# The experts' rows split in two halves of one 128-column stationary operand, two weight passes in place of three, and two of twelve weight pieces multiplied in plain fp32

### What does this kernel compute?

```python
def hier_moe(h, w_group, b_group, w_router, b_router, w_gate, w_up, w_down):
    ...
    def expert_block(args):
        tok, e = args
        xb = x_pad[tok]
        a = jax.nn.silu(xb @ w_gate[e]) * (xb @ w_up[e])
        return a @ w_down[e]
    ...
    y_rows = y_rows.reshape(n_rows, D) * row_w[:, None].astype(y_rows.dtype)
    y = jax.ops.segment_sum(y_rows, row_tok, num_segments=N + 1)[:N]
```

### What does the change do?

The hi half and the lo half of the 64 rows stand side by side as one stationary operand of 128 columns (`xt_pair`, `he_pair`). Each weight piece goes through twice, hi and lo, so 2 matmuls of 128 stationary columns stand for 3 of 64, and the product lo times lo is computed too. The result has 128 partitions, and its two halves have to be added: for gate and up each PSUM bank is copied to SBUF and multiplied with a 128 x 64 matrix `fold` in plain fp32, which adds the halves and transposes at once (the transposes of before drop out); for the outputs ScalarE copies the lower half of the bank to `y_low` and VectorE adds it. The gate weight is applied to the up part on its way out of PSUM. Pieces 8 and 9 (the first two of down) are not split: they are multiplied from `e_raw` in plain fp32 with the 64 unsplit rows, beside 64 zero columns. Pieces 10 and 11 have hi and lo buffers of their own, so five of each. `fin_gain` is loaded after the experts. In the order of work, ScalarE and VectorE split pieces 10, 11 and the next expert's 0 to 2 ahead of the outputs.

```diff
@@ -129,21 +129,21 @@
...
-        e_hi = [at(f"e_hi{r}", [P, 2048], 48 + 8 * r, F32R) for r in range(3)]
-        e_lo = [at(f"e_lo{r}", [P, 2048], 72 + 8 * r, F32R) for r in range(3)]
+        e_hi = [at(f"e_hi{r}", [P, 2048], (48, 56, 64, 128, 182)[r], F32R) for r in range(5)]
+        e_lo = [at(f"e_lo{r}", [P, 2048], (72, 80, 88, 174, 190)[r], F32R) for r in range(5)]
-        xt_hi = at("xt_hi", [P, KT, BLOCK], 112, F32R)
-        xt_lo = at("xt_lo", [P, KT, BLOCK], 116, F32R)
-        he_g = at("he_g", [BLOCK, F], 120)
-        he = at("he", [BLOCK, F], 122)
-        he_hi = at("he_hi", [P, FT, BLOCK], 124, F32R)
-        he_lo = at("he_lo", [P, FT, BLOCK], 125, F32R)
+        xt_pair = at("xt_pair", [P, KT, 2 * BLOCK], 112, F32R)
+        gu_sb = at("gu_sb", [P, 2, F], 120)
+        he = at("he", [P, FT, 2 * BLOCK], 124)
+        he_pair = at("he_pair", [P, FT, 2 * BLOCK], 126, F32R)
+        y_low = [at(f"y_low{r}", [BLOCK, 512], 168 + 2 * r) for r in range(2)]
+        he_g = at("he_g", [P, FT, BLOCK], 172)
-        fin_gain = at("fin_gain", [P, D], 174)
+        fin_gain = at("fin_gain", [P, D], 80)
...
@@ -327,6 +330,10 @@
+        RAW_ONLY = (8, 9)
+        SPLIT = [r for r in range(12) if r not in RAW_ONLY]
+        NS = len(SPLIT)
+        SLOT = {r: r % 3 if r < 8 else r - 7 for r in SPLIT}
...
@@ -433,10 +440,17 @@
                     dst = e_raw[r % 6][:, :]
                 sp.dma_start(dst, src).then_inc(e_land[r % 6], 16)
 
+            def raw_read(b, r):
+
+                if r in RAW_ONLY:
+                    sp.wait_ge(e_used, b * 12 + (r + 1))
+                else:
+                    sp.wait_ge(e_lo_done, b * NS + (SPLIT.index(r) + 1))
+
             def expert(b, e):
 
                 for r in range(12):
-                    sp.wait_ge(e_lo_done, b * 12 + (r - 5))
+                    raw_read(b if r >= 6 else b - 1, (r - 6) % 12)
                     expert_piece(e, r)
 
             def store_rows(t):
...
@@ -466,6 +480,7 @@
                     with sp.If(n_more > b):
                         expert(b + NE, sp.value_load(more_i[0:1, bass.ds(b, 1)], min_val=0, max_val=NE - 1))
             sp.wait_ge(experts_done, 1)
+            sp.dma_start(fin_gain[:, :], final_norm_g.rearrange("(a d) -> a d", a=1).to_broadcast([P, D])).then_inc(fg_land, 16)
             for t in range(TT):
                 sp.dma_start(y_back[t][:, :, :],
                              y_rows.rearrange("(k t p) d -> t p k d", k=2, p=P)[t]).then_inc(back_land[t], 16)
...
@@ -917,62 +937,70 @@
                                        xg[:, k:D:KT], ident[0:BLOCK, 0:BLOCK])
                 ins.then_inc(xg_turned, 1)
-            def passes(o, x_hi, x_lo, w_hi_, w_lo_, start, stop):
-
-                pe.matmul(o, x_hi, w_hi_, start=start, stop=False)
-                pe.matmul(o, x_hi, w_lo_, start=False, stop=False)
-                return pe.matmul(o, x_lo, w_hi_, start=False, stop=stop)
-
-            def gate_up(b):
-                pe.wait_ge(xg_out, b * 2 + 2)
-                for r in range(8):
+            def gate_up(b, pieces):
+                for r in pieces:
                     u, q = r // 4, r % 4
-                    pe.wait_ge(e_lo_done, b * 12 + (r + 1))
+                    pe.wait_ge(e_lo_done, b * NS + (SPLIT.index(r) + 1))
+                    if r == 0:
+                        pe.wait_ge(xg_out, b * 2 + 2)
                     for k in range(4):
                         c = slice(512 * k, 512 * k + 512)
-                        ins = passes(psx[u][0:BLOCK, :], xt_hi[:, 4 * q + k, :], xt_lo[:, 4 * q + k, :],
-                                     e_hi[r % 3][:, c], e_lo[r % 3][:, c], q == 0 and k == 0, q == 3 and k == 3)
+                        pair = xt_pair[:, 4 * q + k, :]
+                        pe.matmul(psx[u][:, :], pair, e_hi[SLOT[r]][:, c], start=(q == 0 and k == 0), stop=False)
+                        ins = pe.matmul(psx[u][:, :], pair, e_lo[SLOT[r]][:, c], start=False, stop=(q == 3 and k == 3))
                     ins.then_inc(e_used, 1)
+            def folded(b, u, out_, sem_):
+
+                wait_alone(pe, out_, b + 1, route_consts, 2)
+                for f in range(FT):
+                    ins = pe.matmul(psx[u][:, BLOCK * f:BLOCK * f + BLOCK], gu_sb[:, u, P * f:P * f + P], fold[:, :],
+                                    start=True, stop=True)
+                ins.then_inc(sem_, 1)
+
             def down(b):
                 wait_alone(pe, he_done, b + 1, consts, 2)
-                for f in range(FT):
-                    ins = pe.transpose(psx[0][:, BLOCK * f:BLOCK * f + BLOCK], he[:, P * f:P * f + P], ident[0:BLOCK, 0:BLOCK])
-                ins.then_inc(he_turned, 1)
                 if not (isinstance(b, int) and b == 0):
-
-                    pe.wait_ge(y_out_a, b * 2)
-                    pe.wait_ge(y_out_d, b * 2)
-                pe.wait_ge(he_split_a, b + 1)
-                pe.wait_ge(he_split_d, b + 1)
+                    pe.wait_ge(y_out, b * 4)
                 for f in range(FT):
                     r = 8 + f
-                    pe.wait_ge(e_lo_done, b * 12 + (r + 1))
+                    if r in RAW_ONLY:
+                        pe.wait_ge(e_land[r % 6], b * 32 + (r // 6 + 1) * 16)
+                    else:
+                        pe.wait_ge(he_split_d, b + 1)
+                        pe.wait_ge(e_lo_done, b * NS + (SPLIT.index(r) + 1))
                     for m in range(4):
                         c = slice(512 * m, 512 * m + 512)
-                        ins = passes(psd[m][0:BLOCK, :], he_hi[:, f, :], he_lo[:, f, :], e_hi[r % 3][:, c],
-                                     e_lo[r % 3][:, c], f == 0, f == FT - 1)
+                        if r in RAW_ONLY:
+                            ins = pe.matmul(psd[m][:, :], he[:, f, :], e_raw[r % 6][:, c], start=(f == 0), stop=False)
+                        else:
+                            pe.matmul(psd[m][:, :], he_pair[:, f, :], e_hi[SLOT[r]][:, c], start=False, stop=False)
+                            ins = pe.matmul(psd[m][:, :], he_pair[:, f, :], e_lo[SLOT[r]][:, c], start=False,
+                                            stop=(f == FT - 1))
                     ins.then_inc(e_used, 1)
+            def expert(b, ahead):
+                gate_up(b, range(6))
+                folded(b, 0, gate_out, gate_folded)
+                gate_up(b, range(6, 8))
+                if ahead:
+                    turn_rows(b + 1)
+                folded(b, 1, up_out, up_folded)
+                down(b)
+
+            pe.wait_ge(xg_zero, 2)
             turn_rows(0)
-            gate_up(0)
-            turn_rows(1)
-            down(0)
-            with pe.Fori(1, NE - 1) as b:
-                gate_up(b)
-                turn_rows(b + 1)
-                down(b)
-            gate_up(NE - 1)
-            down(NE - 1)
+            with pe.Fori(0, NE - 1) as b:
+                expert(b, True)
+            expert(NE - 1, False)
             pe.wait_ge(more_done, 1)
             n_more = pe.value_load(more_i[0:1, MAX_MORE:MAX_MORE + 1], min_val=0, max_val=MAX_MORE)
             with pe.If(n_more > 0):
                 with pe.Fori(0, MAX_MORE) as b:
                     with pe.If(n_more > b):
                         turn_rows(b + NE)
-                        gate_up(b + NE)
-                        down(b + NE)
+                        expert(b + NE, False)
         @block.scalar
         def _(act):
@@ -1256,9 +1284,20 @@
             def e_split(b, r):
                 act.wait_ge(e_land[r % 6], b * 32 + (r // 6 + 1) * 16)
-                if not (isinstance(b, int) and b == 0 and r < 3):
+                first_ = isinstance(b, int) and b == 0
+                if r in (10, 11):
+                    if first_:
+                        act.wait_ge(slot_land, 32)
+                        act.wait_ge(more_done, 1)
+                        for k in range(2):
+                            act.wait_ge(h_store[k], 16 * TT // 2)
+                    else:
+                        act.wait_ge(e_used, b * 12 + (r - 11))
+                elif r >= 3:
                     act.wait_ge(e_used, b * 12 + (r - 2))
-                act.activation(e_hi[r % 3][:, :], e_raw[r % 6][:, :], ACT.Copy).then_inc(e_hi_done, 1)
+                elif not first_:
+                    act.wait_ge(e_used, b * 12 + ((6, 7, 5)[r] - 11))
+                act.activation(e_hi[SLOT[r]][:, :], e_raw[r % 6][:, :], ACT.Copy).then_inc(e_hi_done, 1)
             for t in range(TT):
                 act.wait_ge(r_done, t + 1)
@@ -1278,32 +1317,37 @@
                 act.wait_ge(xg_turned, b + 1)
                 for k in range(2):
-                    act.activation(xt_hi[:, 8 * k:8 * k + 8, :], psx[2 + k][:, :].rearrange("p (k s) -> p k s", k=8),
+                    act.activation(xt_pair[:, 8 * k:8 * k + 8, 0:BLOCK], psx[2 + k][:, :].rearrange("p (k s) -> p k s", k=8),
                                    ACT.Copy).then_inc(xt_high, 1)
```

(115 more changed lines are left out.)

### What does the profiler show before the change?

The page is one execution under the profiler, slowest core; times in us unless marked ns, Lnnn a source line. Parts: engine busy times, 40 slices in busy tenths (PEclk is TensorE's granted clock), DMA queues, the critical chain, the costliest instruction groups (busy, mean ns, idle before and its releaser), DMA issues.

```text
span 2838.0 us, 33668 instructions
## 1 busy us (share of the span) xinstructions
PE 2599.9 (92%) x12293; PEld 1870.0 (66%) x12293; DVE 1638.8 (58%) x1672; ACT 1383.9 (49%) x1405; POOL 262.3 (9%) x178
## 2 busy tenths in 40 slices
PE   7999999899989999999975999999999999999991
PEld 6888688577868899958863555555555555555551
DVE  4322676633242344432244777778777777777775
ACT  4222423532222234432232777677777777767771
POOL 0000000000000000000001221122111122111212
PEclk8999999999989999999986999999999999999995
DMA  4333133014222246513234889899999898989974
GB/s 168 96 96 96 48 101 91 14 36 161 97 103 98 90 141 181 167 23 109 96 148 173 319 331 343 333 341 329 340 335 345 334 343 324 341 333 335 343 294 183
DMA packets 138933, 580.28 MB, mean 204 GB/s; under 512 B 21370, under 2 KB 23680, under 8 KB 83712
## 3 DMA queue, kind: packets, MB, share of 16 engines
q1 hardware_dynamic: 133504, 562.80, 55.5%
q0 software_dynamic: 5376, 16.81, 1.9%
HBM read 571.10 MB, written 25.23 MB: 210 GB/s over the span
## 4 chain that ended last, share of the span: by engine, by line
PE 76%; DVE 9%; ACT 6%; issue 5%; DMA 2%; POOL 0%; ACTq 0%; DVEq 0%; POOLq 0%; SPq 0%
PE psd L618 39%; PE psx L922 5%; PE psx L924 5%; PE psx L923 5%; PE psd L922 5%; PE psd L924 5%; PE psd L923 5%; DVE e_lo L1694 3%; ACT e_hi L1261 2%; ACT L1261 1%; PE psd L866 1%; ACT y_sb L1302 1%; DMA xg<-h_rows,take_idx 1%; PE psx L847 1%; DVE he L1785 1%
## 5 line engine op out<-in xcount | busy, mean ns | idle before, releaser
L1694 DVE TENSOR_TENSOR e_lo<-e_raw,e_hi 128x2048 fp32r<-128x2048 f32 x384 | 871.7, 2290 | 240.2 <-ACT e_hi L1261 237.7
L1261 ACT ACTIVATE e_hi<-e_raw 128x2048 fp32r<-128x2048 f32 x384 | 728.5, 1913 | 239.7 <-PE psd L924 151.3
L1339 DVE TENSOR_TENSOR w_lo<-w_raw,w_hi 128x1024 fp32r<-128x1024 f32 (+1 forms) x240 | 290.9, 1213 | 660.9 <-ACT w_hi L988 660.9
L988 ACT ACTIVATE w_hi<-w_raw 128x1024 fp32r<-128x1024 f32 (+1 forms) x240 | 252.0, 1050 | 779.6 <-PE psd L618 779.6
L922 PE MATMUL psx<-e_hi,xt_hi 128*64 128x512 f32 x1024 | 403.4, 394 | 14.6 <-DVE e_lo L1694 12.6
L924 PE MATMUL psx<-e_hi,xt_lo 128*64 128x512 f32 x1024 | 403.2, 394 | 0.0
L923 PE MATMUL psx<-e_lo,xt_hi 128*64 128x512 f32 x1024 | 403.2, 394 | 0.0
L618 PE MATMUL psd<-w_hi,act_hi 128*128 128x512 f32 (+1 forms) x832 | 321.0, 386 | 6.0 <-DVE act_lo L1400 2.0
L618 PE MATMUL psd<-w_hi,act_lo 128*128 128x512 f32 (+1 forms) x832 | 320.3, 385 | 0.0
L618 PE MATMUL psd<-w_lo,act_hi 128*128 128x512 f32 (+1 forms) x832 | 320.3, 385 | 0.0
L922 PE MATMUL psd<-e_hi,he_hi 128*64 128x512 f32 x512 | 220.9, 431 | 35.6 <-DVE he_lo L1787 34.6
(11 more groups left out here) (300 smaller groups left out, 3194.8 us busy)
## 6 DMA issues: line engine op xcount, KB each, us to landing
e_raw<-in_w_gate_dram SPq DMA_DIRECT2D x128, 1024.0 KB, 7.9
e_raw<-in_w_up_dram SPq DMA_DIRECT2D x128, 1024.0 KB, 4.8
e_raw<-in_w_down_dram SPq DMA_DIRECT2D x128, 1024.0 KB, 5.7
w_raw<-in_w_in_dram SPq DMA_DIRECT2D x72, 512.0 KB, 3.6
w_raw<-in_w_ckv_dram SPq DMA_DIRECT2D x64, 512.0 KB, 3.6
w_raw<-in_w_out_dram SPq DMA_DIRECT2D x32, 512.0 KB, 3.6
w_raw<-in_w_cq_dram SPq DMA_DIRECT2D x32, 512.0 KB, 3.6
w_raw<-in_w_co_dram SPq DMA_DIRECT2D x32, 512.0 KB, 3.6
```

Of the source, the lines that this page charges most:

```text
L988: act.activation(w_hi[j % 2][:, :, 0:w], w_raw[j % 4][:, :, 0:w], ACT.Copy).then_inc(hi_done, 1)
L1261: act.activation(e_hi[r % 3][:, :], e_raw[r % 6][:, :], ACT.Copy).then_inc(e_hi_done, 1)
L1339: dve.tensor_tensor(w_lo[j % 2][:, :, 0:w], w_raw[j % 4][:, :, 0:w], w_hi[j % 2][:, :, 0:w].bitcast(F32), ALU.subtract).then_inc(lo_done, 1)
L1694: dve.tensor_tensor(e_lo[r % 3][:, :], e_raw[r % 6][:, :], e_hi[r % 3][:, :].bitcast(F32), ALU.subtract).then_inc(e_lo_done, 1)
```

### How long did it take before?

| what | value |
|---|---|
| median of 3 runs | 2832.73 us (2831.27 to 2835.03) |
| the profiled execution, its span | 2838.0 us |
| TensorE matmul busy | 2599.9 us (92%) |
| VectorE busy | 1638.8 us (58%) |
| ScalarE busy | 1383.9 us (49%) |
| chain that ended last, by engine | PE 76%, DVE 9%, ACT 6% |
| VectorE split e_lo (L1694), 384 pieces | 871.7 us, 2290 ns each |
| ScalarE split e_hi (L1261), 384 pieces | 728.5 us, 1913 ns each |
| expert matmuls into psx (L922, L923, L924) | 1024 each, 394 ns mean |
| expert matmuls into psd (L922, L923, L924) | 512 each, 431, 423 and 424 ns mean |

### What did the forecast say?

VectorE and ScalarE's loop was to bound each expert: 28.6 us of VectorE work plus waits of 1.5, 2.5 and 5 us, 37.6 us, 38.2 with clock loss. Times 31, +14 us, plus 3 at the end: 2850 us, 2798 to 2910.

### What happened to the run time?

Run time went down by 1.6%.

The kernel after takes 2786.95 us (median of 4 runs, 2783.73 to 2792.58) against 2832.23 us before (four runs here, three of them in the table above): a ratio of 0.9836, 95% interval 0.9824 to 0.9848, so 1.6% less, clear of the noise. The profiled execution's span is 2790.7 us.

A forecast was written before the change was run, and what follows sets the result against it.

The forecast's parts named there:

- ScalarE's table load of 1.28 us ... must pass: In each new expert, VectorE waits for ScalarE's table load and the 1.9 us split of piece 3: 2.5 us.
- an expert takes 37.76 us: Period of the kernel before, from one pair of output slices to the next, with TensorE setting the pace.
- the forecast's own 38.2 us: Average expert period of the kernel after: 37.6 us, raised because some experts lose one or two microseconds to reduced clock.
- the clock term: TensorE's pause before piece 3 brings reduced clock; some experts lose one or two microseconds, so 38.2 us on average, not 37.6.
- the loop of ScalarE and VectorE: Sets the new expert's pace: 28.6 us of VectorE work plus waits of 1.5, 2.5 and 5 us, 37.6 us.
- the pause before piece 3: In each new expert TensorE idles some 5 us before piece 3.
- DMA doesn't bind: The DMA share of 0.91 in the kernel before would allow 34.4 us an expert, below the forecast 37.6 us.
- TensorE is off the pace: In the new experts TensorE needs 31 to 33 us with transposes and folds, and no longer sets the pace.
- VectorE's work: Per new expert: ten splits, 22.9 us, and up copy, rows, product, its split and four additions, about 5.7 us: 28.6 us.
- The plain fp32 matmuls: In down of each new expert: 8 plain fp32 matmuls at 0.9 to 1.2 us, 7 to 9 us.
- the late `fin_gain`: At the kernel's end, loading `fin_gain` after the experts adds about 3 us.

### Why was the prediction wrong?

The forecast was 2850 us, slower, from 2798 to 2910 us; the kernel took 2786.95 us, 45 us faster, below the range.

**The main cause.** The restructured experts alone are worth 3 us: with the table loads put back into ScalarE's loop the new kernel took 2831.11 us, against 2833.93 us for the kernel before (0.9986, 0.9974 to 0.9997). The other 44 us come from the two table loads of 1.28 us that the change takes out of each pass by putting ScalarE's first expert ahead of its loop. They count because in the new structure the chain runs through ScalarE and VectorE: one load lay between the outputs and the split of piece 3. In the old structure, which TensorE paced, the same edit gains nothing: 2840.14 us with the rows gathered early, against 2835.19 us for that gather alone. Neither half of the change gives the 45 us without the other. Which part of the new structure puts the load into the chain, the fewer passes or the new order of splits and outputs, was not run apart.

**The step that failed: "ScalarE's table load of 1.28 us ... must pass".** The forecast put this load into the new expert's chain, ahead of the split of piece 3. It was read from the kernel before and carried over, though the diff changed the loop that makes it. In the kernel after the loop has none. 31 times 1.28 us is 40 us; measured, 44 us. With the loads in, the 2831.11 us lie inside the range, though still not on the slower side.

**The second: "an expert takes 37.76 us".** This was the period of the old kernel from which the change was reckoned. It was one of 31 intervals, and one without a stretch at reduced clock. The mean from first to last output is 38.95 us, so the base was 1.19 us too low, 37 us in all. The reduced clock was charged to the kernel after and forgotten in the kernel before, whose own timeline has intervals of 37.8 and of 39.0 to 40.6 us. By the true base, the forecast's own 38.2 us for the new structure would have meant 31 x 0.75 = 23 us saved and 3 lost, 2813 us. So this term gave the forecast its wrong sign, and it is 37 of the 63 us by which the forecast was off.

**What went the other way: the clock term, and the wait on weights.** The new period was forecast at 37.6 us, and 0.6 us more for a reduced clock, 38.2 us. With the loads in, the profiled execution has 39.06 us (2779.06 - 1568.09 over 31; its time, 2841.9 us, is 11 us above the median of its kernel, which makes 0.35 us of the difference). Its seven intervals with the clock at 1.00 over piece 8 last 37.9 us, so the loop of ScalarE and VectorE was reckoned well and the clock term was too small. The forecast charged the clock behind the pause before piece 3. It costs more over the plain fp32 matmuls of piece 8: they hold that piece's buffer, the loads behind it stand, and between the intervals at 37.9 us and those at 40.5 to 40.8 us ScalarE's wait for weights grows from 1.3 to 4.0 us. "DMA doesn't bind" was argued from the mean share, 0.91, and a mean doesn't show such a wait. With half of the plain fp32 matmuls left out, the kernel after took 2738.31 us, 48.6 us less. Why the clock stays at 1.00 over piece 8 in some experts and not in others stays open: TensorE waits 1.6 us ahead of it in either case.

**What held.** TensorE is off the pace: its busy time fell from 475 to 438 us in 500, although an expert takes less time. VectorE's work was put at 28.6 us an expert and is 369.16 / 500 x 37.41 = 27.6. The plain fp32 matmuls were put at 7 to 9 us and take 8.6. The pause before piece 3 was put at 5 us; it is 4.1 us with the loads in and 2.7 us without, and behind it the clock is granted at 0.50, the lower of its two levels (1.2 GHz); matmuls start 0.43 us apart there for 0.23. The end of the kernel is 3.1 us longer for the 3 us forecast, but part of that agreement is luck: the forecast put all of it on the late `fin_gain`, and 1.2 us of it are the longer outputs.

**Where the passes' gain went.** Cutting the third pass in the old structure, with nothing else, gave 2715.4 us, 118 us less, and a DMA share of 0.98. The new structure with the loads in gives 3 us. If the gain of the passes is the same in both, some 115 us are spent on what the new structure adds in the chain; that it is the same was not shown. Half of the plain fp32 is 49 us, measured with the loads out. How the rest divides between the other half, the fold of gate and up with silu behind it, and the added halves of the outputs was not run and stays open.

### What carries over to other kernels?

Count what an automatic step puts into a loop (ScalarE's table loads above all) in the program that is built, before and after: an edit of the loop's entry can take out a load in each pass, and its worth depends on which engine sets the pace. Take a period from first to last over all passes, not from one, and read a mean DMA share together with what holds the buffers. Look at the granted clock where slow matmuls hold a buffer. When passes are cut on the pacing engine, the stages that become the chain (here a buffer held by slow matmuls, the outputs before the next split) must be short, or they take the gain.

### What did the runs show that was not expected?

Taking work away from an engine off the pace made the old kernel 50 us slower: with ScalarE's first expert taken out of its loop, and so without the table loads, it took 2883.72 us against 2833.93 us, because the gathered rows came late. GpSimd's issue of the indirect store took 2.98 us in the kernel before, 4.33 us in that run, and 0.94 us in the kernel after, where it starts while VectorE waits, 0.26 us ahead of its next split. The Trainium skill, GPSIMD Engine Reference, section "Specifications", says that GpSimd shares its SBUF interfaces with VectorE and that instructions with two SBUF inputs contend; the splits have two. The short issue beside a waiting VectorE and the long ones beside its splits agree with it, though no run here measured the port by itself. The step from 2.98 to 4.33 us it leaves open, for VectorE was busy during all of the first and 4.06 us of the second.

The table load stands at 1283 ns in every row. The Trainium skill, ScalarE: Activation LUTs, section "What ACT_TABLE_LOAD costs", adds a drain of about 1.38 us to the same 1283 ns. The trace of the new kernel with the loads put back shows no such drain around the load at the loop's head: 2038.08 + 1.19 = 2039.27, the load starts at 2039.29, and the next split at 2040.59, 1.32 us in all. Taking out both loads of a pass was worth 44 / 30 = 1.5 us, not two such switches, since the one ahead of silu lay in a wait of some 5 us.
